# First stage of a one-core decoder step: six w_ada slots, interleaved conditioning, and another split of the h work

### What does this kernel compute?

```python
def adaln(c, w_ada, b_ada):
    m = jnp.einsum('nd,de->ne', jax.nn.silu(c), w_ada) + b_ada      # w_ada: 1024 x 6144
    return tuple(jnp.split(m[:, None, :], 6, axis=-1))

def run_layer(x, ada, layer_w, nsa_fn, pool_hist, first_pos):
    ...
    shift1, scale1, gate1, shift2, scale2, gate2 = ada
    h = rms_norm(x, g_pre_mix) * (1.0 + scale1) + shift1
    q, kv_c, kv_s, kv_w, g_nsa, u, g_merge = project_in(h, w_in)
    ...
```

### What does the change do?

In the first block `wa` gets six slots for four; three scratch tiles (`sq`, `crow`, `csig`) move to slab 0, where `h_hi` comes later. TensorE's order is mixed anew: conditioning steps stand between the turns of x. ScalarE makes h of the odd tiles (`make_h`, with scale and bias) and cuts the first weight unit before the high part of tile 2. VectorE makes h of the even tiles and all eight low parts; GpSimd makes the low parts of the two weight units and nothing else here. In the second block unit 1 is multiplied before conditioning step 0, step 1 comes in the middle of unit 2, the weights of unit 2 are loaded before the first two pieces of w_ada, and the page table after all of them.

```diff
--- before.py
+++ after.py
@@ -286,7 +286,7 @@
         with ExitStack() as st:
             at = buf.slabs(2)
             xt = at("xt", [P, NB + 1, D])
-            NR = 4
+            NR = 6
             wa = at("wa", [P, NR, KD, AC])
             NPAIR = KD // 2
             NA = 2 * NPAIR
@@ -295,10 +295,11 @@
             arow = at("arow", [P, NA, AC])
             c_pad = at("c_pad", [P, KD, STRIP])
             fold = at("fold0", [P, 1 + NS])
-            sq = at("sq", [P, D])
             vrow = at("vrow", [NVEC, P])
-            crow = at("crow", [1 + NS, D])
-            csig = at("csig", [1 + NS, D])
+            early = buf.slabs(0)
+            sq = early("sq", [P, D])
+            crow = early("crow", [1 + NS, D])
+            csig = early("csig", [1 + NS, D])
             ss, ms, rs, rt = (at(n, [P, NB + 1]) for n in ("ss", "ms", "rs", "rt"))
             iot = at("iot", [P, 16])
             tp = [psum(st, f"tp{i}", [P, 512]) for i in range(3)]
@@ -311,16 +312,14 @@
             vT_done, ada_done, arow_ready, adaT_done = sem("vT_done"), sem("ada_done"), sem("arow_ready"), sem("adaT_done")
             squares_ready, ms_ready, root_ready, x_scaled = sem("squares_ready"), sem("ms_ready"), sem("root_ready"), sem("x_scaled")
             xT_done, xT_act, xT_dve, xs_turned = sem("xT_done0"), sem("xT_by_act"), sem("xT_by_dve"), sem("x_samples_turned")
-            h_made, hhi_ready, hlo_pool, hlo_dve = (sem(n) for n in ("h_made", "hhi_ready", "h_lo_by_pool", "h_lo_by_dve"))
-            ada_copied = sem("ada_copied")
+            h_by_dve, h_by_act, hhi_ready, hlo_ready = (sem(n) for n in ("h_by_dve", "h_by_act", "hhi_ready", "hlo_ready"))
+            ada_copied, pair_ready = sem("ada_copied"), sem("pair_ready")
             dve_chain, act_chain = sem("dve_chain0"), sem("act_chain0")
 
             NORM = ((0, NB // 2), (NB // 2, NB + 1))
             BY_ACT = (4, 5, 6, 7, 9, 11, 13, 15)
             BY_DVE = tuple(e for e in range(2 * KD) if e not in BY_ACT)
-            LO_BY_POOL, LO_BY_DVE, LO_SHARED, MID = (0, 2, 5), (1, 3, 4), (6, 7), T // 2
-            pool_los = {k: n + 1 for n, k in enumerate(LO_BY_POOL + LO_SHARED)}
-            dve_los = {k: n + 1 for n, k in enumerate(LO_BY_DVE + LO_SHARED)}
+
 
             def vec(at_row):
                 return vecs[:, at_row:at_row + KD].unsqueeze(2).broadcast_to([P, KD, 1 + NS])
@@ -399,9 +398,17 @@
                         act.wait_ge(ada_done, c + 1)
                         act.activation(arow[:, c], adaP[c % 2][:], ACT.Copy).then_inc(arow_ready, 1)
 
+                    def make_h(k):
+
+                        act.wait_ge(pair_ready, k // 2 + 1)
+                        evicted(act, k)
+                        evicted(act, KD + k)
+                        x = xT[:, k, 0:TP]
+                        act.activation(x, x, ACT.Identity, bias=ada[:, k, 0:1], scale=sc1[:, k, 0:1]).then_inc(h_by_act, 1)
+
                     def h_high(k):
 
-                        act.wait_ge(h_made, k + 1)
+                        act.wait_ge(h_by_act if k % 2 else h_by_dve, k // 2 + 1)
                         act.activation(h_hi[:, k], xT[:, k], ACT.Copy).then_inc(hhi_ready, 1)
 
                     squares(0)
@@ -409,26 +416,36 @@
                     act.wait_ge(squares_ready, 1)
                     squares(1)
                     root(1)
-                    for e in range(4, 8):
-                        take_x(e)
-                    for c in range(4):
-                        copy_row(c)
-                    for e in range(9, 2 * KD, 2):
-                        take_x(e)
+                    take_x(4)
+                    take_x(5)
+                    copy_row(0)
+                    take_x(6)
+                    take_x(7)
+                    copy_row(1)
+                    copy_row(2)
+                    take_x(9)
+                    take_x(11)
                     h_high(0)
+                    copy_row(3)
+                    take_x(13)
+                    make_h(1)
                     h_high(1)
                     copy_row(4)
+                    take_x(15)
+                    gin.cut_hi(act, 0, 0, first=True)
+                    copy_row(5)
                     h_high(2)
-                    copy_row(5)
+                    make_h(3)
                     h_high(3)
-                    gin.cut_hi(act, 0, 0, first=True)
                     h_high(4)
                     copy_row(6)
+                    make_h(5)
                     h_high(5)
                     copy_row(7)
+                    gin.cut_hi(act, 0, 1, first=True)
+                    make_h(7)
                     h_high(6)
                     h_high(7)
-                    gin.cut_hi(act, 0, 1, first=True)
 
                 @block.gpsimd
                 def _(pool):
@@ -461,20 +478,7 @@
                         pool.tensor_scalar(invcnt[:, g], iot[:], float(2 << g), None, ALU.min)
                     last = pool.memset(cmask[:, :, NCB:NCB + 2], MAX_FLOOR)
                     last.then_inc(consts_ready, 1)
-
-                    def h_rest(k, e=T):
-
-                        c = slice(0 if e == T else MID, T)
-                        pool.wait_ge(hhi_ready, k + 1)
-                        pool.tensor_tensor(h_lo[:, k, c], xT[:, k, c], h_hi[:, k, c].bitcast(F32), ALU.subtract)\
-                            .then_inc(hlo_pool, 1)
-
-                    h_rest(0)
-                    h_rest(2)
                     gin.cut_lo(pool, 0, 0)
-                    h_rest(5)
-                    h_rest(6, MID)
-                    h_rest(7, MID)
                     gin.cut_lo(pool, 0, 1)
 
                 @block.tensor
@@ -502,10 +506,8 @@
                     def turn_ada(c):
 
                         pe.wait_ge(arow_ready, c + 1)
-                        if c == 4:
-                            pe.wait_ge(ada_copied, 2)
-                        elif c == 6:
-                            pe.wait_ge(ada_copied, 3)
+                        if c % 2 == 0 and c:
+                            pe.wait_ge(ada_copied, c // 2)
                         for n in range(AC // P):
                             e = c % 2 * KD + c // 2 * 2 + n
                             last = pe.matmul(tp[0][:, e * 16:e * 16 + 1 + NS], arow[:, c, n * P:(n + 1) * P], fold[:], start=True, stop=True)
@@ -526,39 +528,40 @@
                     def first_unit(k0, k1):
 
                         for k in range(k0, k1):
-                            if k in LO_BY_POOL + LO_SHARED:
-                                pe.wait_ge(hlo_pool, pool_los[k])
-                            if k in LO_BY_DVE + LO_SHARED:
-                                pe.wait_ge(hlo_dve, dve_los[k])
+                            pe.wait_ge(hlo_ready, k + 1)
                             for n, (a, x) in enumerate(((w.hi, h_hi), (w.hi, h_lo), (w.lo, h_hi))):
                                 for c in range(NCH):
                                     last = pe.matmul(gin.accs[0][:, c, 0:CH], a[:, 0, k], x[:, k, c * CH:(c + 1) * CH],
                                                      start=(k == 0 and n == 0), stop=(k == KD - 1 and n == 2), skip_group_check=True)
                         return last
 
-                    turn_x(0, KD)
+                    turn_x(0, 4)
                     condition(0)
+                    turn_x(4, 8)
                     condition(1)
                     turn_ada(0)
+                    condition(2)
                     turn_ada(1)
-                    condition(2)
-                    condition(3)
-                    turn_ada(2)
-                    turn_ada(3)
-                    turn_x(KD, 2 * KD)
+                    pe.wait_ge(x_scaled, 2)
                     for k in range(KD):
                         last = pe.transpose(tp[0][:, 256 + k * NS:256 + (k + 1) * NS], xt[0:NS, NB, k * P:(k + 1) * P], ident[0:NS, 0:NS])
                     last.then_inc(xs_turned, 1)
+                    turn_x(8, 12)
+                    turn_ada(2)
+                    condition(3)
+                    turn_x(12, 14)
+                    turn_ada(3)
                     condition(4)
+                    turn_x(14, 16)
                     condition(5)
                     turn_ada(4)
                     turn_ada(5)
                     pe.wait_ge(gin.lo_ready, 1)
-                    first_unit(0, 3)
+                    first_unit(0, 2)
                     condition(6)
-                    first_unit(3, 4)
+                    first_unit(2, 4)
+                    condition(7)
                     turn_ada(6)
-                    condition(7)
                     first_unit(4, 5)
                     turn_ada(7)
                     first_unit(5, KD).then_inc(gin.done, 1)
@@ -611,46 +614,47 @@
                         chain.then_wait(dve.scalar_tensor_tensor(sc1[:, k], ada[:, KD + 2 * p:KD + 2 * p + 2], 1.0,
                                                                  vec(VG_PRE_MIX)[:, k], ALU.add, ALU.mult))
```

(64 more changed lines are left out.)

### What does the profiler show before the change?

The page is one execution under the profiler, slowest core; times in us unless marked ns, Lnnn a source line. Parts: engine busy times, 40 slices in busy tenths (PEclk is TensorE's granted clock), DMA queues, the critical chain, the costliest instruction groups (busy, mean ns, idle before and its releaser), DMA issues. The chain is left out here.

```text
span 1789.6 us, 28743 instructions
## 1 busy us (share of the span) xinstructions
PE 1631.1 (91%) x11514; PEld 1518.6 (85%) x11514; DVE 1120.7 (63%) x1853; ACT 663.2 (37%) x1288; POOL 470.3 (26%) x307
## 2 busy tenths in 40 slices
PE   4699996899999999989999887999999799999996
PEld 3599985788778878769989877999999799999985
DVE  5311117556577777763364577777777888888745
ACT  5100003445455656542252344332333343333222
POOL 2321101000000000000254444322222666666521
PEclk9799997999999999998999988999999899999997
DMA  9345436211111001123612222345545733334331
GB/s 308 95 109 139 107 95 197 61 48 53 40 32 40 28 29 29 51 91 124 188 54 92 69 95 65 102 146 157 155 131 178 249 131 131 131 136 137 107 119 71
DMA packets 211817, 193.24 MB, mean 108 GB/s; under 512 B 47013, under 2 KB 179217, under 8 KB 211649
## 3 DMA queue, kind: packets, MB, share of 16 engines
q1 hardware_dynamic: 203971, 181.18, 33.2%
q10 hardware_dynamic: 7718, 10.29, 1.7%
HBM read 143.83 MB, written 49.92 MB: 108 GB/s over the span
## 5 line engine op out<-in xcount | busy, mean ns | idle before, releaser
L1404 PE MATMUL gate_ps<-h_hi,gate_w_cut 128*128 128x344 f32 x768 | 224.7, 341 | 7.4 <-ACT gate_sum L1527 5.2
L2544 POOL TENSOR_TENSOR s_w_lo<-s_w_raw,s_w_hi 128x512 fp32r<-128x512 f32 x84 | 123.8, 1481 | 310.1 <-DVE s_w_raw L3029 255.2
L2288 ACT ACTIVATE s_w_hi<-s_w_raw 128x512 fp32r<-128x512 f32 x196 | 115.1, 624 | 181.8 <-DVE s_w_raw L3029 107.2
L2818 PE MATMUL ff_acc<-fq_hi,s_w_hi 128*128 128x258 f32 x784 | 160.0, 286 | 12.7 <-DVE yq L3170 7.1
L2818 PE MATMUL ff_acc<-fq_hi,s_w_lo 128*128 128x258 f32 x784 | 159.3, 285 | 0.0
L2818 PE MATMUL ff_acc<-fq_lo,s_w_hi 128*128 128x258 f32 x784 | 159.0, 284 | 0.0
L1404 PEld LDWEIGHTS gate_ps<-h_hi,gate_w_cut 128*128 128x128 f32 x768 | 139.4, 190 | 14.5 <-ACT gate_sum L1527 7.7
L3170 DVE TENSOR_TENSOR yq<-yq,ff_acc 128x516 f32<-128x516 f32 x180 | 122.3, 685 | 40.8 <-PE ff_acc L2818 38.3
L1595 DVE TENSOR_TENSOR p_lo<-pT,p_hi 128x512 fp32r<-128x512 f32 (+1 forms) x148 | 101.3, 686 | 67.0 <-ACT p_hi L1511 66.6
L1500 ACT ACTIVATE prob<-scores,bias 128x640 f32<-128x640 f32 (+7 forms) x192 | 106.0, 558 | 95.2 <-DVE bias L1568 46.7
L2818 PEld LDWEIGHTS ff_acc<-fq_hi,s_w_hi 128*128 128x128 f32 x784 | 122.8, 191 | 14.2 <-DVE s_w_lo L3037 7.4
(11 more groups left out here) (405 smaller groups left out, 4237.1 us busy)
## 6 DMA issues: line engine op xcount, KB each, us to landing
s_w_raw<-in_w_ff_dram SPq DMA_DIRECT2D x120, 256.0 KB, 4.6
fq_raw<-f_pairs SPq DMA_DIRECT2D x49, 516.0 KB, 6.9
wa_rest<-in_w_ada_dram SPq DMA_DIRECT2D x16, 1024.0 KB, 5.4
f_pairs<-f_stage SPq DMA_DIRECT2D x14, 1032.0 KB, 4.3
f_pairs<-f_stage SPq DMA_DIRECT2D x14, 774.0 KB, 7.4
gate_spill<-gate_sum SPq DMA_DIRECT2D x48, 172.0 KB, 1.9
gates<-gate_spill SPq DMA_DIRECT2D x16, 516.0 KB, 4.8
wa<-in_w_ada_dram SPq DMA_DIRECT2D x8, 1024.0 KB, 10.8
```

Of the source, the lines that this page charges most:

```text
L1404: last = pe.matmul(gps[:, 0:CH], gw_cut[:, 1 - u % 2, a, k], h[:, k, c * CH:(c + 1) * CH], start=(k == 0 and n == 0), stop=(k == KD - 1 an ...
L2288: act.activation(w_hi[s][:], w_raw[s][:], ACT.Copy).then_inc(ws_hi, 1)
L2544: pool.tensor_tensor(w_lo[s][:], w_raw[s][:], w_hi[s][:].bitcast(F32), ALU.subtract).then_inc(ws_lo_pool, 1)
L2818: last = pe.matmul(to[:, c], a, x[:, c * HQ:(c + 1) * HQ], start=(first and k == 0 and n == 0), stop=(k == len(xs) - 1 and n == 2), skip_g ...
```

### How long did it take before?

| what | value |
|---|---|
| time, median of 3 runs | 1796.92 us (1793.26 to 1799.9) |
| the profiled execution | 1791.34 us, its span 1789.6 us |
| TensorE busy, mean granted clock | 1631.1 us (91%), 0.958 |
| last product of the first unit starts, its line | 71.38 us, L535 |
| first operation of the second block's TensorE | 78.17 us, L717 |
| one `make_h` on VectorE: at 46.30 us / at 42.69 us | 0.81 us / 2.84 us |
| one `h_rest` on VectorE: at 47.03 us / at 40.08 us | 1.23 us / 2.68 us |
| GpSimd's two `h_rest` from 39.18 us | 5.80 us |
| 16 products of a conditioning step at 59.60 us | 1.07 us |
| the same at 78.17 us | 1.93 us |
| unit 1, first to last start of products | 80.03 to 91.70 us |

### What happened to the run time?

The kernel now needs 0.82% less time.

The changed kernel takes 1781.66 us (median of 4 runs, 1779.05 to 1783.43) where the kernel before, measured beside it, takes 1795.83 us (median of 4, 1793.26 to 1799.9). The ratio is 0.9918, with a 95% interval of 0.9895 to 0.9941: 14.2 us less, or 0.8%. The span of the profiled execution goes from 1789.6 to 1780.4 us.

What follows compares the result with a forecast made beforehand. The first 72 us were taken as bound by a chain through several engines, not TensorE. Savings of 10 + 6.2 + 1.5, given as about 17.5 us, led to a forecast of 1780 us, range 1771 to 1789.

Steps and rivals of the forecast that it cites:

- 10 in the first block: First weight unit of the first block: it ends near 61 to 62 us, 10 us earlier.
- 6.2 for a load that no longer stands ahead of unit 1: Second block: its second unit no longer stands behind the first w_ada load, 6.2 us less.
- 1.5 for the slow clock behind that gap: Second block, after the w_ada gap: about 1.5 us less; 16 products take 1.93 us there, 1.07 warm.
- The first block as a whole: First block: first product about 9.5 us earlier, about 3 us wait at the last pair, unit ends 10 us earlier.
- The reason for it: First block: weight's high part ahead of h tiles 2 to 7, GpSimd relieved; first product starts about 9.5 us earlier.
- GpSimd beside VectorE: First block: GpSimd's low parts of h stretch VectorE's operations running beside them, 0.81 us alone, 2.84 us beside them.
- The second block: Second block: 6.2 us less without the w_ada wait, and about 1.5 us for the slow clock after it.
- Later stages shift as they are: Stages behind the first two blocks: they only start earlier, so the whole gain of about 17.5 us stays.
- The other side: First stage: TensorE stands behind w_ada landings, VectorE falls behind with low parts, clock stays low; gain lost, near 1800 us.

### Why was the prediction right, and where its steps were off?

The prediction was 1780 us, in a range of 1771 to 1789, from a sum of 17.5 us: 10 in the first block, 6.2 for a load that no longer stands ahead of unit 1, 1.5 for the slow clock behind that gap. (The three terms add to 17.7.) Measured were 1781.66 us, 14.2 us under the 1795.83 of the kernel before, with a 95% interval of 10.6 to 18.9 us. So the forecast gain lies within that interval, and the profiles have to tell which terms held.

**The main cause.** TensorE waits less in the first 80 us, in two places that add up. In the profiles the third block, which is the stage behind all the units of `w_in`, starts 16.86 us earlier (250.33 for 267.19): 9.90 us come from the first block, where TensorE now starts the first unit at 40.20 us for 50.51, and 6.96 from the second, where a wait of 6.15 us for a w_ada load is gone. With only the changed first block the kernel fell by 12.0 us and the third block started 9.97 us earlier; with only the changed second block it fell by 8.1 us, and the way from the first unit to the third block took 189.01 us for 195.81.

That the two places add up rests on these starts: the times alone, 12.0 and 8.1, make 20.1 us where the whole change gave 14.2, and their intervals (6.8 to 13.1, 5.0 to 11.0) are too wide to test it.

In the first block, of the two steps tried alone, the place where the first weight unit is cut gave the more: with that alone moved, in the kernel before, the last product of the unit started at 65.20 us for 71.38 and the time fell by 7.4 us. With only GpSimd's low parts of h given to VectorE it started at 66.40 and the time fell by 4.7 us. The intervals of these two times overlap, so which of the two steps is worth more in time is not shown.

**The first block as a whole: right.** Expected were a first product 9.5 us earlier, a wait of about 3 us before the last two tiles, and a unit that ends 10 us earlier. The first product came 10.3 us earlier (40.20 for 50.51), the wait was 3.9 us, and the last product started 9.90 us earlier.

**The reason for it: incomplete.** The step was that the weight's high part, cut ahead of h tiles 2 to 7, and GpSimd's relief let the first product start as soon as the weight is ready. With just these two steps in the kernel before, the weight was ready at 39.84 us but the first product started at 45.20, and the last product of the unit started 7.05 us earlier, not 9.9; the time fell by 7.6 us, hardly more than with the cut alone. The turn of a conditioning step, which TensorE has ahead of the unit, waited 5.37 us for ScalarE's copy of its row. Some 2 us of that came with the moved cut: GpSimd made it at 37.50 us, and a short VectorE operation beside it took 2.20 us for 0.18, just ahead of the first h tile, which started at 39.91 us for 37.18. In the changed kernel TensorE's waits for such rows are 0.6 us in all, for 3.7 before. That the first steps are conditioned and turned while the loads still arrive was named in the prediction but given no term; the first h tile starts at 30.84 us in the changed kernel, for 37.18 before. What the two steps leave open is 2.85 us. With four slots and all h tiles on VectorE in the changed kernel, its first unit's last product started 1.49 us later, though its time, 17.9 us under before, does not show a loss. The other 1.36 us go with the mixed order, by which that kernel's first block differs from the one with the two steps: its first product started at 41.15 us for 45.20, its last at 62.97 for 64.33. Both remainders are near the 1.01 us by which two traces of the same first block differed (71.38 and 72.39 us), so their sizes are not settled; the 4.05 us at the first product are clear of it.

**GpSimd beside VectorE: right.** Reading the long VectorE operations as a cost of GpSimd's held: with GpSimd's low parts of h given to VectorE in the kernel before, and nothing else changed, `make_h` of tile 3 took 0.81 us for 2.84, and the kernel fell by 4.7 us. With all eight low parts on VectorE, TensorE's wait before tile 6 in the changed kernel grew only from 3.2 to 3.9 us. About 1 us of the 3.9 comes from GpSimd still: its second weight cut runs beside a short VectorE operation on the way to tile 6, which took 1.22 us for 0.18.

**The second block: right in kind, 0.7 us too much.** Expected were 7.7 us, the trace shows 6.96. To the first product of unit 1 it saves 8.65 - 1.21 = 7.44 us (80.03 - 71.38 against 62.69 - 61.48). From there to the third block it takes 187.64 us for 187.16, since the conditioning step that stood ahead now lies within: 1.07 us at the full clock where it took 1.93 at the slow one. Two small costs were not in the terms: the block's start itself still costs TensorE 0.3 us, and the last products of the first unit took 0.89 us for 0.64, as they now ran partly at the slow clock.

**Later stages shift as they are: right, as far as the spread lets one tell.** The profiles alone seem to say that 7.7 us of the lead were given back, as only 9.2 us are left at the end. But the changed kernel and six others with the same later stages, with parts of the change in the first block, the second or both, took 1526.1 to 1530.3 us from the third block to the end, wherever that block started, and only the profiled execution of before took 1522.4; four of the seven have its second block as well (1526.1 to 1529.1), so a cost of the changed second block is not what sets it apart. In the attention stage the seven took 450.1 to 451.0 us and it took 447.7, with a granted clock of 0.99 in place of 0.98 against the changed kernel. Its 1791.34 us also lie under all 23 timed results of the same kernel in three comparisons, the lowest of which is 1793.26. So most of the give-back belongs to that one execution and not to the change; a cost of a microsecond or two in the later stages cannot be told from the spread of the seven. Why the clock was granted a little more freely there is open.

**The other side did not happen.** TensorE does stand behind the w_ada landings in its own order, but in 23 to 37 us it worked 13.2 of 14 us (6.37 us in 23 to 30 and 6.87 in 30 to 37), at the full clock. Later its clock did fall twice for a short time, to a mean of 0.55 in 41.25 to 44.60 us and 0.50 in 58.90 to 61.48, but over 37 to 50 us the mean was 0.87, for 0.64 before.

### What carries over to other kernels?

Where a first product needs inputs from three engines, look at what each engine has ahead of the cut it makes, and move the input whose data landed first to the front; here the weight lay ready at about 36 us (with the cut moved to the front it began at 36.01, as the load landed) and was cut at 46.53. Look also at what the moved operation will then run beside: on GpSimd at 37.5 us it held up VectorE on its way to the first h tile. A load that feeds a side task (here w_ada at the start of a block) should not stand ahead of work whose data are already there. Before a missing gain is explained, compare the length of unchanged stages over several kernels: here one profiled execution differed by 4 to 8 us from seven others over the same 1520 to 1530 us of code.

### What did the runs show of the hardware?

A very short VectorE operation waits as long as a long one behind GpSimd. With GpSimd relieved, a `SCALAR_TENSOR_TENSOR` of 128x18 elements took 2.09 us at 44.78 us, where it takes 0.18 elsewhere: it ended at 46.87, and GpSimd's weight cut of 2.35 us, begun at 44.48, at 46.83. In the kernel before with both the cut moved and GpSimd relieved, a `TENSOR_TENSOR` of 128x16 took 2.20 us for 0.18 and ended at 39.87, GpSimd's at 39.84. The changed kernel has one too (1.22 us at 52.54), on the way to its last pair of h tiles. By the Trainium skill, SBUF — State Buffer, section "SBUF: two separate sides", the port pair that the two engines share is an exclusive lock held for a whole instruction, and a VectorE operation with two SBUF inputs needs it against a GpSimd operation that reads SBUF. The traces agree, as the short operations end within 0.04 us of GpSimd's.

The clock after a gap: in the changed kernel TensorE waits 3.93 us before tile 6 (53.80 to 57.73 us), and 1.2 us after it resumes its products go at half speed (three in 1.06 us for 0.63). The granted clock is 1.00 of the full 2.4 GHz during the wait and 0.50, the 1.2 GHz level, in 58.90 to 61.48 us. In the kernel before with the cut moved and GpSimd relieved the wait was 2.61 us, and the clock stayed at 1.00 in 61.87 to 64.95. So the last two tiles took 4.64 us (57.73 to 62.37) against 3.08 (61.87 to 64.95). The length of the last wait alone does not sort the cases, though: the changed kernel's first product, at 40.20 us behind a wait of only 1.76 us, was followed by half speed as well, after TensorE had worked 1.17 of the last 3.5 us.
